# Hybrid SSD and MoE step: the opening reordered, and fourteen constant products on TensorE

**Profile.** How to read it: one execution, slowest core, us unless ns; L and a number is a source line. 1 busy time by engine, 2 the same in 40 slices (tenths; PEclk the granted TensorE clock), 3 DMA queues, 4 the chain that set the end, 5 groups by cost and what they waited for, 6 DMA issues and landing times.

```text
span 1727.2 us, 25811 instructions
## 1 busy us (share of the span) xinstructions
PE 1633.3 (95%) x9328; PEld 1402.6 (81%) x9328; DVE 1360.7 (79%) x1740; ACT 1094.3 (63%) x1137; POOL 92.0 (5%) x89
## 2 busy tenths in 40 slices
PE   5899979999998999799999999999999999999994
PEld 4797869999997989488888888888888888888883
DVE  4788985677676754689798798888888897997984
ACT  5455544566664543477677777777776777776773
POOL 0011100111110000000000000000000000000000
PEclk9998989999999999899999999999999999999997
DMA  5385857599995535499999999999999999999995
GB/s 164 123 191 137 211 146 199 138 289 261 273 308 166 165 101 171 146 372 361 354 393 352 368 382 353 377 378 351 377 372 359 384 366 349 390 360 355 393 350 177
DMA packets 264105, 494.98 MB, mean 287 GB/s; under 512 B 11126, under 2 KB 168054, under 8 KB 263729
## 3 DMA queue, kind: packets, MB, share of 16 engines
q1 hardware_dynamic: 249792, 456.39, 75.5%
q0 software_dynamic: 8400, 30.25, 7.7%
q10 hardware_dynamic: 5844, 7.41, 1.3%
HBM read 476.38 MB, written 17.83 MB: 286 GB/s over the span
## 4 chain that ended last, share of the span: by engine, by line
PE 79%; DVE 10%; DMA 5%; ACT 3%; issue 2%; DVEq 0%; POOL 0%; ACTq 0%; SPq 0%; POOLq 0%
PE bank L1443 12%; PE bank L1445 12%; PE bank L1444 12%; PE bank L1034 6%; PE bank L1465 6%; PE bank L1464 6%; PE bank L1466 6%; PE bank L1035 6%; PE bank L1036 6%; ACT part L398 2%; DVE raw_r L405 2%; PE bank L1417 1%; DMA out_dram<-raw_w 1%; DVE part L405 1%; DMA raw_w<-in_ssd_w_in_dram 1%
## 5 line engine op out<-in xcount | busy, mean ns | idle before, releaser
L2153 DVE TENSOR_TENSOR raw_r<-raw_w,part 128x2048 fp32r<-128x2048 f32 x336 | 759.3, 2289 | 129.7 <-ACT part L947 125.4
L947 ACT ACTIVATE part<-raw_w 128x2048 fp32r<-128x2048 f32 x336 | 635.4, 1917 | 150.8 <-DMA raw_w<-in_moe_w_gu_dram 114.2
L1443 PE MATMUL bank<-part,xh 128*128 128x512 f32 x896 | 358.3, 400 | 1.9 <-DVE xl L2108 1.9
L1445 PE MATMUL bank<-part,xl 128*128 128x512 f32 x896 | 354.5, 396 | 0.0
L1444 PE MATMUL bank<-raw_r,xh 128*128 128x512 f32 x896 | 354.5, 396 | 0.0
L1034 PE MATMUL bank<-ah,part 128*128 128x264 f32 x928 | 273.5, 295 | 8.8 <-DVE xT L1788 3.9
L1036 PE MATMUL bank<-al,part 128*128 128x264 f32 x928 | 265.2, 286 | 0.0
L1443 PEld LDWEIGHTS bank<-part,xh 128*128 128x128 f32 x896 | 168.3, 188 | 41.5 <-issue 2.1
L1445 PEld LDWEIGHTS bank<-part,xl 128*128 128x128 f32 x896 | 168.4, 188 | 41.1
L1444 PEld LDWEIGHTS bank<-raw_r,xh 128*128 128x128 f32 x896 | 168.6, 188 | 39.3
L1034 PEld LDWEIGHTS bank<-ah,part 128*128 128x128 f32 x928 | 177.8, 192 | 14.3 <-issue 7.5
(11 more groups left out here) (400 smaller groups left out, 2129.5 us busy)
## 6 DMA issues: line engine op xcount, KB each, us to landing
raw_w<-in_moe_w_gu_dram SPq DMA_DIRECT2D x227, 1024.0 KB, 5.3
raw_w<-in_moe_w_down_dram SPq DMA_DIRECT2D x112, 1024.0 KB, 5.0
raw_w<-in_ffn_w_gu_dram SPq DMA_DIRECT2D x44, 512.0 KB, 7.2
raw_w<-in_ssd_w_in_dram SPq DMA_DIRECT2D x20, 1024.0 KB, 5.4
raw_w<-in_sgu_w_in_dram SPq DMA_DIRECT2D x16, 1024.0 KB, 5.7
raw_w<-in_ffn_w_down_dram SPq DMA_DIRECT2D x16, 704.0 KB, 7.8
raw_w<-in_state_ssm_dram SPq DMA_DIRECT2D x16, 512.0 KB, 6.7
raw_w<-in_ssd_w_out_dram SPq DMA_DIRECT2D x8, 1024.0 KB, 5.7
```

Source lines behind the costliest of these rows:

```text
L947: act.activation(first_half(ND + n, 0, SLOT), raw_w[:, q, :], ACT.Copy).then_inc(S("part1"), 1)
L1443: mm(out, xh[:, k, :], w[0][:, kk, c], start=(k == 0), stop=False)
L1445: ins = mm(out, xl[:, k, :], w[0][:, kk, c], start=False, stop=(k == DT - 1))
L2153: tt(second_half(ND + n, 0, SLOT), raw_w[:, q, :], first_half(ND + n, 0, SLOT).bitcast(F32), ALU.subtract).then_inc(S("part2"), 1)
```

**Starting point.**

| what | value |
|---|---|
| timed executions, median (lowest to highest of 3) | 1729.3 us (1727.91 to 1736.26) |
| profiled execution, span | 1727.2 us |
| granted TensorE clock, mean | 0.979 |
| PE busy | 1633.3 us (95%) |
| DVE busy | 1360.7 us (79%) |
| ACT busy | 1094.3 us (63%) |
| POOL busy | 92.0 us (5%) |
| loads of `ssd_w_in` tiles | 20 of 1024 KB, median 5.4 us to landing |

**Task.**

```python
def rmsnorm(x, g):
    xf = x.astype(jnp.float32)
    y = xf * lax.rsqrt(jnp.mean(xf * xf, axis=-1, keepdims=True) + EPS)
    return (y * g.astype(jnp.float32)).astype(x.dtype)

def ssd_mixer(h, conv_prev, ssm_prev, w_in, conv_w, conv_b, dt_bias, a_log, d_skip, gnorm_w, w_out):
    proj = h @ w_in
    z = proj[..., :D_INNER]
    xbc = proj[..., D_INNER:D_INNER + CONV_DIM]
    dt_raw = proj[..., D_INNER + CONV_DIM:]
    ...
    xbc = jax.nn.silu(causal_dwconv(xpad, conv_w, conv_b, L))
    ...
    dt = jax.nn.softplus(dt_raw.astype(jnp.float32) + dt_bias.astype(jnp.float32))
    a_neg = -jnp.exp(a_log.astype(jnp.float32))
    ...

# layer 0: h = h + ssd_mixer(rmsnorm(h, norm_mix[0])), h = h + swiglu(rmsnorm(h, norm_ffn[0]))
# layer 1: h = h + sgu_mixer(rmsnorm(h, norm_mix[1])), h = h + moe_swiglu(rmsnorm(h, norm_ffn[1])), final rmsnorm
```

**Patch.** The load of the first norm's weights goes first and gets a semaphore of its own (`g_in`). The loads of the convolution state and of the three rows of head constants move from ScalarE's queue to GpSimd's. TensorE transposes only the first norm's eight rows at the start, then runs fourteen products of `ones` and `causal` into bank 6, whose results nobody reads; the transposes of the other vectors come behind the token transposes. ScalarE's half of the first weight tile's split moves from before the root to behind the fourth scaled block, and VectorE's half behind all eight. ScalarE copies the rest of V behind the scaled blocks. In the projection ScalarE makes the residual copy of a block before it waits for the next column tile, instead of behind that tile's scaled copy.

```diff
--- before.py
+++ after.py
@@ -551,6 +551,10 @@
                                pattern=[[1, P]], channel_multiplier=-1).then_inc(S("consts"), 1)
             pool.iota(tokn[:, 0:3], pattern=[[P, 3]], base=0, channel_multiplier=1).then_inc(S("consts"), 1)
             pool.iota(tokn[:, 3:4], pattern=[[0, 1]], base=T, channel_multiplier=1).then_inc(S("consts"), 1)
+            pool.dma_start(crow, i["state_conv"][0].rearrange("b k n -> (b k) n")).then_inc(S("crow_in"), 16)
+            for k, row in enumerate(("ssd_dt_bias", "ssd_a_log", "ssd_d")):
+                for w in range(2):
+                    pool.dma_start(hrow[k:k + 1, H * w:H * w + H], i[row]).then_inc(S("crow_in"), 16)
             pool.dma_start(o[5][0, :, 0:2, :], i["state_conv"][0, :, 1:3, :]).then_inc(S("conv_out"), 16)
 
             def weighted(g):
@@ -643,7 +647,8 @@
         @block.scalar
         def _(act):
             own = Order(act, S("act_own"))
-            rows = [("norm_mix", 0, 0), ("norm_mix", 1, 8), ("norm_ffn", 0, 16), ("norm_ffn", 1, 24)]
+            act.dma_start(vrow[0:8, 0, :], i["norm_mix"][0].rearrange("(t p) -> t p", p=P)).then_inc(S("g_in"), 16)
+            rows = [("norm_mix", 1, 8), ("norm_ffn", 0, 16), ("norm_ffn", 1, 24)]
             for name, row, at_ in rows:
                 act.dma_start(vrow[at_:at_ + 8, 0, :], i[name][row].rearrange("(t p) -> t p", p=P)).then_inc(S("v_in"), 16)
             for src, at_, n in ((i["norm_final"], 32, 8), (i["ssd_gnorm"][0], 40, 16), (i["ssd_conv_b"][0], 56, 24),
@@ -651,30 +656,29 @@
                 act.dma_start(vrow[at_:at_ + n, 0, :], src.rearrange("(t p) -> t p", p=P)).then_inc(S("v_in"), 16)
             act.dma_start(vrow[0:96, 1, :], i["ssd_conv_w"][0].rearrange("k (t p) -> (k t) p", p=P)).then_inc(S("v_in"), 16)
             act.dma_start(vrow[96:128, 1, :], i["sgu_b_in"][0].rearrange("(t p) -> t p", p=P)).then_inc(S("v_in"), 16)
-            act.dma_start(crow, i["state_conv"][0].rearrange("b k n -> (b k) n")).then_inc(S("crow_in"), 16)
-            for k, row in enumerate(("ssd_dt_bias", "ssd_a_log", "ssd_d")):
-                for w in range(2):
-                    act.dma_start(hrow[k:k + 1, H * w:H * w + H], i[row]).then_inc(S("v_in"), 16)
             act.wait_ge(S("pool_own"), 4)
             act.activation(warm, ones[0:1, 0:1], ACT.Sqrt)
             act.wait_ge(S("x_in"), 32)
             act.wait_ge(S("ssx_clear"), 1)
             act.activation(xn[:, 0, :], xtok[:, 0, :], ACT.Square, accum_out=ssx[:, 0:1]).then_inc(S("xn_ready"), 1)
-            split_1(act, 0)
             act.wait_ge(S("ms_ready"), 1)
             act.activation(rsx, ssx, ACT.Sqrt).then_inc(S("root_ready"), 1)
             act.wait_ge(S("rsx_ready"), 1)
             act.activation(xn[:, 0, :], xtok[:, 0, :], ACT.Copy, scale=rsx[:, 0:1]).then_inc(S("xn_ready"), 1)
             act.wait_ge(S("first_tr"), 1)
-            act.activation(V[:, :], psum[5][:, 0:240], ACT.Copy).then_inc(S("vec_ready"), 1)
-            act.activation(hcol, psum[5][0:2 * H, 240:243], ACT.Copy).then_inc(S("vec_ready"), 1)
+            act.activation(V[:, 0:8], psum[5][:, 0:8], ACT.Copy).then_inc(S("vec_ready"), 1)
             act.wait_ge(S("wdt_in"), 16)
             act.activation(wdth[:, :, :, :], wdt.unsqueeze(2).to_broadcast((P, DT, 2, H)), ACT.Copy).then_inc(S("wdt1"), 1)
-            act.wait_ge(S("vec_ready"), 2)
+            act.wait_ge(S("vec_ready"), 1)
             for m in nk:
+                if m == 4:
+                    split_1(act, 0)
                 act.wait_ge(S("first_tr"), m + 2)
                 act.activation(ah[:, m, :], psum[(2, 3, 4, 7)[m % 4]][:, 0:T], ACT.Copy,
                                scale=V[:, NM[0] + m:NM[0] + m + 1]).then_inc(S("a1"), 1)
+            act.wait_ge(S("first_tr"), DT + 2)
+            act.activation(V[:, 8:240], psum[5][:, 8:240], ACT.Copy).then_inc(S("vec_ready"), 1)
+            act.activation(hcol, psum[5][0:2 * H, 240:243], ACT.Copy).then_inc(S("vec_ready"), 1)
             split_1(act, 1)
 
             def squares(n, before_, ahead):
@@ -705,6 +709,9 @@
             for n in range(CT):
                 if n % 2 == 0:
                     split_1(act, n // 2 + 2)
+                if 1 <= n <= DT:
+                    act.wait_ge(S("x_tr"), n)
+                    act.activation(xT[:, n - 1, :], psum[7][:, 0:T], ACT.Copy).then_inc(S("x_ready"), 1)
                 act.wait_ge(S("proj"), n + 1)
                 w3 = CW + 3 * CT + XO[n]
                 act.activation(xbc[:, XO[n], 0:NP_], psum[(0, 1, 4)[n % 3]][:, 0:NP_], ACT.Copy,
@@ -715,9 +722,6 @@
                     own.did(act.activation(dtw, dtw, ACT.Exp, scale=-1.0))
                     own.settle()
                     act.activation(dtw, dtw, ACT.Ln, bias=1.0).then_inc(S("dt_log"), 1)
-                if 1 <= n <= DT:
-                    act.wait_ge(S("x_tr"), n)
-                    act.activation(xT[:, n - 1, :], psum[7][:, 0:T], ACT.Copy).then_inc(S("x_ready"), 1)
                 if n == 8:
 
                     act.wait_ge(S("dt_ready"), 1)
@@ -992,10 +996,10 @@
         def _(pe):
             mm, tr = pe.matmul, pe.transpose
             pe.wait_ge(S("consts"), 3)
-            pe.wait_ge(S("v_in"), 16 * 17)
-            tr(psum[5][:, 0:112], vrow[0:112, 0, :], ident[0:112, 0:112])
-            tr(psum[5][:, 112:240], vrow[:, 1, :], ident[:, :])
-            tr(psum[5][0:2 * H, 240:243], hrow, ident[0:3, 0:3]).then_inc(S("first_tr"), 1)
+            pe.wait_ge(S("g_in"), 16)
+            tr(psum[5][:, 0:8], vrow[0:8, 0, :], ident[0:8, 0:8]).then_inc(S("first_tr"), 1)
+            for k in range(14):
+                mm(psum[6][:, 0:P], ones[:, :], causal[:, :], start=True, stop=True)
 
             def token_rows(bank, src, m):
 
@@ -1010,8 +1014,13 @@
                     pe.wait_ge(S("a2"), m - 3)
                 token_rows((2, 3, 4, 7)[m % 4], xn, m).then_inc(S("first_tr"), 1)
 
-            pe.wait_ge(S("crow_in"), 16)
-            pe.wait_ge(S("vec_ready"), 2)
+            pe.wait_ge(S("v_in"), 16 * 10)
+            pe.wait_ge(S("crow_in"), 16 * 7)
+            pe.wait_ge(S("vec_ready"), 1)
+            tr(psum[5][:, 0:112], vrow[0:112, 0, :], ident[0:112, 0:112])
+            tr(psum[5][:, 112:240], vrow[:, 1, :], ident[:, :])
+            tr(psum[5][0:2 * H, 240:243], hrow, ident[0:3, 0:3]).then_inc(S("first_tr"), 1)
+            pe.wait_ge(S("vec_ready"), 3)
             for half in range(2):
                 for t in range(12):
                     ins = tr(psum[5 + half][:, 24 * t:24 * t + 24], crow[:, P * (12 * half + t):P * (12 * half + t) + P],
@@ -1530,18 +1539,19 @@
             dve.nop().then_inc(S("rsx_ready"), 1)
             ts(xn[0:NS, 2, :], xtok[0:NS, 2, :], rsx[0:NS, 2:3], None, ALU.mult).then_inc(S("xn_ready"), 1)
             ts(xn[:, 1, :], xtok[:, 1, :], rsx[:, 1:2], None, ALU.mult).then_inc(S("xn_ready"), 1)
-            split_2(dve, 0)
             dve.wait_ge(S("wdt1"), 1)
             tt(wdtl[:, :, :, :], wdt.unsqueeze(2).to_broadcast((P, DT, 2, H)), wdth[:, :, :, :].bitcast(F32), ALU.subtract).then_inc(S("wdt2"), 1)
-            dve.wait_ge(S("vec_ready"), 2)
+            dve.wait_ge(S("vec_ready"), 1)
             for m in nk:
                 dve.wait_ge(S("a1"), m + 1)
                 stt(out=al[:, m, :], in0=psum[(2, 3, 4, 7)[m % 4]][:, 0:T], scalar=V[:, NM[0] + m:NM[0] + m + 1],
                     in1=ah[:, m, :].bitcast(F32), op0=ALU.mult, op1=ALU.subtract).then_inc(S("a2"), 1)
+            split_2(dve, 0)
             split_2(dve, 1)
+            dve.wait_ge(S("vec_ready"), 3)
             w012 = V[:, CW:CW + 3 * CT].rearrange("p (k t) -> p t k", k=3)
             for half in range(2):
-                dve.wait_ge(S("first_tr"), half + 2 + DT)
+                dve.wait_ge(S("first_tr"), half + 3 + DT)
                 step(tt(cprod, psum[5 + half][:, 0:288].rearrange("p (t b k) -> p t b k", t=12, b=NS),
                         w012[:, 12 * half:12 * half + 12, :].unsqueeze(2).to_broadcast((P, 12, NS, 3)), ALU.mult))
                 step(dve.tensor_reduce(convP[:, 12 * half:12 * half + 12, :], cprod, AX, ALU.add))
```

**Outcome.** The kernel needs nearly the same time, 0.42% less.

Eight executions of the changed kernel take 1722.15 us in the median (1719.23 to 1725.89), eight of the kernel before 1730.27 us (1725.73 to 1736.26). The ratio is 0.9958, with a 95% interval of 0.9948 to 0.9968: 7.3 us faster, between 5.5 and 9.0 us. The profiled execution took 1722.28 us, and its span is 1720.5 us.

What follows compares the result with a forecast made beforehand. The change acts in the first 75 us, where TensorE waits for serial work of ScalarE and VectorE. Gain 3.5 + 7.0 - 2 = 8.5 us, so 1729.3 - 8.5 = 1720.8, said as 1721 us; range 1713 to 1727.

Steps and rivals of the forecast that it cites:

- The root: Opening, ScalarE: the root runs at about 11.7 us instead of 15.63, so the first transposes begin 3.9 us earlier.
- What was kept of the earlier root: Opening: of the 3.9 us and a faster clock, 2.5 to 4.5 us are left, 3.5 in the sum.
- The third weight tile: Two-slot weight ring: requested some 3 us later, it could hold up ScalarE, stall later tiles and give 1739 us; slower 0.04.
- The late copy of V: Opening, behind the scaled blocks: the 24 small state transposes wait for it; no size of its own.
- The constant products: Opening, TensorE: the fourteen end some microseconds before 13.7 us, so little of a raised clock is expected to last.
- The residual copies: Projection's column tiles: copied earlier, seven waits of 1.0 us a block fall under the products, 7.0 us.
- 2 for VectorE: Projection: VectorE's dt block behind the fifth tile pushes back about 2 us of the 7.0 us from the residual copies.
- the sum: Whole forecast gain: 3.5 + 7.0 - 2 = 8.5 us.

**Why the prediction was right, and where its terms were off.**

The prediction said 1721 us, in a range of 1713 to 1727, with faster by over 0.5% and within 0.5% equally likely. Measured were 1722.15 us and a gain of 0.42% (0.32% to 0.52%).

**The main cause.** The changed kernel is 7.3 us faster because two serial stretches in its first 80 us got shorter. The measure is the issue of the first loads of the recurrent state, behind these stretches (called the first state load below): it came at 82.21 us in the kernel before and at 73.11 in the changed one, 9.1 us earlier. About 5 us of it are the opening's. There ScalarE stood at a 1 MB weight tile that its next step, the root, does not need; with the residual copies put back and the new opening kept, the first state load was 4.9 us earlier than before and the kernel took 0.9973 of the time before (0.9962 to 0.9983). About 4 us are those of the residual copies, ScalarE's copies of the transposed tokens to `xT`: moved alone in the kernel before they gave 4.5 us there, and 0.9995 of the time (0.9984 to 1.0007).

In the opening the order of the first tile's split decides. With that split put back in front of the root, and everything else of the change left in, the kernel took 0.9993 of the time before (0.9980 to 1.0005) instead of 0.9958, and the first state load came at 80.54 us. That is 7.4 us lost, more than the opening had gained, as without this move the rest of the new opening is a loss: the first tile's scaled copy came 2.3 us later than in the kernel before (0.8 of it a later landing of the weight tile, whose cause was not tried). So 7.4 is not the share of this one move in the 9.1: the opening's parts don't add. The move alone, in the kernel before, was not run.

**The root: right mechanism, term too small.** The prediction took the root from 15.63 to about 11.7 us, because it took the time at which the mean squares were ready as fixed. It wasn't: in the kernel before ScalarE issued eighteen loads first, so that its load of the activation table, which stands ahead of the squares, began at 8.89 us and the squares at 10.30. With seven of them on GpSimd's queue the table load begins at 5.68 us, the root runs at 9.27 us and the transposes start 6.3 us earlier, not 3.9. With these seven loads put back on ScalarE's queue the transposes started at 13.56 us, 2.25 us later than in the changed kernel and 4.1 us earlier than in the kernel before, which is nearly the 3.9 of the prediction; the first state load was 2.0 us later. The diff had this move in it, and the row `ACT_TABLE_LOAD` with 8.89 us of idle time "issue" ahead of it was the one to read. The Trainium skill ("Trainium Kernel Development and Optimization", section Key Constraints) says that issuing DMAs from several engines only saves the sequencer's issue time. The trace agrees: what was saved is ScalarE's issue time, and it was worth 2 us at the first state load, as it stood ahead of the squares and the root.

**What was kept of the earlier root: term too small.** Of the earlier transposes and a faster clock I estimated 3.5 us (2.5 to 4.5) to be left; up to the first column tile's scaled copy it was 5.1 us. The third weight tile, the strongest way to a slower time, was no trouble. Its slot was free only about 1.4 us later than before, not 3 (VectorE's half of the first split ended at 19.8 us before and near 21.2 after); ScalarE waited 5.5 us for it, but it had landed by 26.45 us, and the first tile's product was ready only at 30.23. The 1739 us named for that way had no sum behind them. The late copy of V did cost what was named: the small transposes start 1.2 us behind the token transposes instead of at once.

**The constant products: right.** The fourteen products without a reader were said to end too early for a raised clock to last. They end at 7.9 us and TensorE is then idle until 11.31. The granted clock by stretches (busy time of PE, PEld, DVE, ACT, POOL, then PEclk, DMA share and GB/s) shows it falling in this gap and staying at half until the projection:

```profile
2.70:7.90 5.20, 5.20 (x29) 5.03 (x28) 1.29 (x3) 2.21 (x3) 4.09 (x8) 1.00 1.15 314
7.90:11.30 3.40, 0.03 (x1) 0.00 (x0) 2.83 (x6) 2.05 (x6) 0.00 (x0) 0.81 0.99 200
11.30:18.00 6.70, 6.69 (x25) 3.85 (x26) 3.29 (x7) 4.96 (x10) 0.00 (x0) 0.50 0.70 230
18.00:27.00 9.00, 8.49 (x51) 8.05 (x52) 7.20 (x9) 3.23 (x6) 0.00 (x0) 0.50 0.54 172
```

Without the products the token transposes take the same 6.63 us and the kernel the same time (0.9959, 0.9947 to 0.9970). With twenty-eight of them, up to the first token transposes, these take 4.19 us, yet the clock is at half again for the dt products: ahead of its fall, near 18.9 us, TensorE had waited 1.62 us for the late copy of V and begun the small transposes. Which of the two let it fall was not tried. The longer run of products gave 1.4 us at the first state load and nothing measurable in the time. The Trainium skill ("TensorE: Matmul & The Clock Gate", section What's actually happening) says that "the default state is throttled, and activity releases the throttle". The trace agrees as far as it goes: the clock fell near 10.0 us, in the idle stretch behind the products, and rose again while TensorE was at work. The release was late, though: the clock stayed at 1.2 GHz through the token transposes and rose to 2.4 GHz near 27.0 us, behind 5 us of 264-column products.

**The residual copies: right mechanism, term too large by about 1 us.** ScalarE's copy of a transposed token block was said to hold up TensorE's next transposes seven times, for 1.0 us each: 7.0 us, less 2 for VectorE. The price of a block was right: from one block's transposes to the next it takes 4.54 us before (62.76 to 67.30) and 3.47 after (52.80 to 56.27). But the step that said the wait falls under the products held for five of the seven blocks only. Before two of them TensorE still waited, 0.95 and 0.59 us, because ScalarE came to these two copies only at 34.18 us, behind the activations of dt with their table loads, and at 38.45, behind a split. So up to the eighth tile's transposes the copies gave 5.9 us (a lead of 11.0 us there against 5.1 at the first tile). Then TensorE waited 3.51 us for VectorE, which had its work on dt between the column tiles, instead of 1.51, which is the 2 us that were said, and 3.9 us are left. Put back, the copies cost 4.2 us at the first state load, and moved alone in the kernel before they gave 4.5.

**From the opening to the end.** The first state load came out 9.1 us earlier where the sum had 8.5, and 7.3 us (5.5 to 9.0) arrived in the time. That 1721 lies so near to the 1722.15 measured is in part luck: the opening was 1.6 us better than its term, the copies 1.1 us worse, and between 1 and 2 us of the rest did not arrive. The issue of later weight loads by SyncE tells how far ahead the changed kernel's trace is: 8.7 us at the first load of `sgu_w_in` (480 us in the kernel before), and 5.5 us at the first of `sgu_w_out` (584 us). In this stretch its clock falls where the kernel before kept the full one. The first row is of the kernel before, the second of the changed kernel, at the same place of the program (8.7 us earlier):

```profile
508.00:512.00 4.00, 3.48 (x27) 3.41 (x28) 1.54 (x5) 2.11 (x3) 0.00 (x0) 1.00 1.09 364
```

```profile
499.30:503.30 4.00, 2.58 (x14) 2.58 (x15) 2.26 (x4) 2.11 (x3) 0.00 (x0) 0.77 1.09 358
```

In both, TensorE is busy for only 2.0 of the 4 us before that, while VectorE splits two tiles; one time the clock falls there, the other time not. Without the constant products the changed kernel's profiled execution kept the full clock at this place and was 9.1 us ahead at the mark of 584 us. So such a fall is no fixed consequence of the change. Nor does the lead always shrink: up to the final loads (1713.00 us in the kernel before) it went from 9.1 us at the first state load to 6.9 in the changed kernel, but from 9.7 to 12.1 without the constant products, from 10.5 to 11.7 with twenty-eight of them and from 4.5 to 6.3 with the copies alone; in the other three it shrank by 0.5 to 2.0. The three in which it grew are each the trace of the fastest execution of its kernel, so they show the spread and not the mean. Whether a part of the opening's gain is lost later in every execution stays open: for the copies alone 4.5 us at the first state load stand against 0.9 us in the time (2.8 at most), for the copies put back 4.2 us against some 2.6 (0.9973 against 0.9958), and the intervals, about 2 us each way, don't settle it.

**What to carry to other kernels.**

An engine that works in program order should not meet a wait for a large transfer ahead of a short step that others wait for: here undoing that order alone took back all of the gain that can be measured. Before the time at which such a step's input is ready is taken as fixed, read what the engine did ahead of it, its issue of loads too. Before a wait is said to fall under other work, read for each block whether the engine that has to end it is free by then. A warm-up of TensorE that was followed by 3.4 us of idle time gave nothing here; one that reached the first real work made that work faster (4.19 us instead of 6.63), but the clock fell again behind the next wait, and the whole time showed no difference.

**What the runs showed of the hardware that was not expected.**

- In these traces the granted clock is shown as 1.00 ahead of its first change, whatever the pace. In the kernel before, the stretch from 0 to 32 us has a granted clock of 1.00, but its 264-column products took 0.42 us and started 0.22 us apart, the pace of 1.2 GHz; without the constant products the stretch from 11.3 to 27 us also shows 1.00 with the same slow rows. With the products the same stretch is granted 0.50, for transposes of the same length. In the changed kernel too, half a microsecond holds four or five of the constant products' rows up to 6.7 us and seven behind it, with 1.00 shown for both. So the mean clocks of whole executions, 0.979 before and 0.972 after, can't be compared either: without the products, which changed nothing in the time, it is 0.977 to 0.981. Durations have to be read beside the clock.
- Issuing eighteen loads (0.1 to 288 KB each) held ScalarE from 0.8 to 8.86 us, about 0.45 us each, and the table load, which depends on none of them, stood behind them.
- The first weight tile, requested at 2.2 us both times, let its split begin at 13.82 us in the kernel before and at 14.62 us in the changed kernel with the split put back, each time right at its landing. Where these 0.8 us come from (the small loads now come from two queues) was not tried.
